# YOCO step with an S5 layer: transfers, sample columns and norm sums in another order around the first GLU

## What was changed

SyncE's list of work in the S5 loop is put in another order: the `TM` rows come ahead of the store of the part before, and in the last part the load of part 1 comes ahead of it too. The states `fin` and `hs` are stored by SyncE instead of ScalarE. All three pieces of `X` are loaded after the last piece of `Z` has landed, where the first piece was issued ahead of that load and the others right behind it. The sample columns of `Z` are split in two groups (six tiles, two tiles) instead of four. `states(q)` waits ahead of its first half for all of the outputs of the part before, where each half waited for its own. In the norms beside products, the sums of a column chunk and their spreading come one half product earlier.

```diff
@@ -450,20 +450,21 @@
             const(ptab[:], d["page_table"])
 
 
-            def load_x(n):
-                sp.dma_start(X[:, :, cs(n)], d["x_t"].rearrange("(k p) t -> p k t", p=P)[:, :, cs(n)]
-                             ).then_inc(x_in[n], 16)
-
             sp.wait_ge(s5_zero, 1)
             for q in range(PARTS):
-                if q:
-                    sp.wait_ge(s5_gelu, 8 * q)
-                    store_part(sp, q - 1)
                 sp.wait_ge(s5_kc, 2 * q + 2)
                 if q:
                     sp.wait_ge(s5_y, 8 * q)
                 for n in range(0, L, 2):
                     load_blocks(sp, n)
+                if q:
+                    sp.wait_ge(s5_gelu, 8 * q)
+                    if q == PARTS - 1:
+                        sp.wait_ge(z_out, ZN * (PARTS - 2))
+                        sp.wait_ge(s5_g, 2 * PARTS)
+                        sp.wait_ge(s5_k, 2 * PARTS)
+                        load_part(sp, 1)
+                    store_part(sp, q - 1)
                 if q == PARTS - 2:
                     sp.wait_ge(s5_h, 2 * (PARTS - 1))
                     for r in range(2):
@@ -472,9 +473,6 @@
                     sp.wait_ge(z_out, ZN)
                     load_part(sp, 0)
                 if q == PARTS - 1:
-                    sp.wait_ge(s5_g, 2 * PARTS)
-                    sp.wait_ge(s5_k, 2 * PARTS)
-                    load_part(sp, 1)
                     sp.wait_ge(z_out, ZN * (PARTS - 1))
                     load_part(sp, 2)
                     sp.wait_ge(t_in, 256 * PARTS)
@@ -484,13 +482,17 @@
                     sp.wait_ge(s5_gelu, 8 * PARTS)
                     store_part(sp, q)
                     sp.wait_ge(s5_fin, 1)
-                    load_x(0)
+                    sp.wait_ge(s5_vsc, PARTS)
+                    sp.dma_start(d["ssm_p"], fin[:]).then_inc(ssm_out, 16)
+                    sp.dma_start(d["ssm_s"], hs[:]).then_inc(ssm_out, 16)
 
             sp.wait_ge(z_out, ZN * PARTS)
             load_part(sp, 3)
 
-            for n in range(1, NC):
-                load_x(n)
+            sp.wait_ge(z_in[3], 48)
+            for n in range(NC):
+                sp.dma_start(X[:, :, cs(n)], d["x_t"].rearrange("(k p) t -> p k t", p=P)[:, :, cs(n)]
+                             ).then_inc(x_in[n], 16)
 
             def load_units(first, last):
                 with sp.Fori(0, (last - first) // 4) as b:
@@ -822,10 +824,9 @@
                 act.wait_ge(z_in[k // 2], 48)
                 a.activation(by_step(act_hi[:, k, 0:SEQ]), by_place(Z[:, k, 0:SEQ]), ACT.Copy).then_inc(z_hi, 1)
 
-            def z_samples(q):
-                act.wait_ge(z_in[q], 48)
-                ks = slice(KQ * q, KQ * q + KQ)
-                a.activation(act_hi[:, ks, SEQ:T], Z[:, ks, SEQ:T], ACT.Copy).then_inc(zs_hi, 1)
+            def z_samples(first, last):
+                act.wait_ge(z_in[2 if last <= 6 else 3], 48)
+                a.activation(act_hi[:, first:last, SEQ:T], Z[:, first:last, SEQ:T], ACT.Copy).then_inc(zs_hi, 1)
 
             def weight_high(u):
                 act.wait_ge(w_in[u], 16)
@@ -847,27 +848,21 @@
                     act.wait_ge(s5_y, 8 * (PARTS - 1))
                     for k in range(0, 2):
                         z_high(k)
-                    z_samples(0)
                 gelu(q, 0, 4)
                 if q == PARTS - 1:
                     for k in range(2, 4):
                         z_high(k)
-                    z_samples(1)
-                    act.wait_ge(s5_fin, 1)
-                    act.wait_ge(s5_vsc, PARTS)
-                    act.dma_start(d["ssm_p"], fin[:]).then_inc(ssm_out, 16)
-                    act.dma_start(d["ssm_s"], hs[:]).then_inc(ssm_out, 16)
                 gelu(q, 4, 8)
                 if q == PARTS - 1:
                     for k in range(4, 6):
                         z_high(k)
-                    z_samples(2)
+                    z_samples(0, 6)
                 if q + 1 < PARTS:
                     initial(q + 1)
                     kernel_rows(q + 1)
+            z_samples(6, KT)
             for k in range(6, KT):
                 z_high(k)
-            z_samples(3)
 
             def glu(m, n):
                 act.wait_ge(gl_ready, m * 3 + (n + 1))
@@ -1376,8 +1371,8 @@
 
                     cb, sb_ = (x[:, am].rearrange("p a i j -> p a (i j)") for x in (CB, SB))
                     g0, g1 = Vp[:, 0, am, :], Vp[:, 1, am, :]
-                    if q:
-                        dve.wait_ge(s5_y, 8 * (q - 1) + 4 * m + 4)
+                    if q and m == 0:
+                        dve.wait_ge(s5_y, 8 * q)
                     tt(H[:, 0, am, NS + 1:HW_], g0, cb, ALU.mult)
                     v_.scalar_tensor_tensor(E[:, 0, am, :], g1, -1.0, sb_, ALU.mult, ALU.mult)
                     tt(H[:, 1, am, NS + 1:HW_], g0, sb_, ALU.mult)
@@ -1444,34 +1439,32 @@
                 tt(by_step(act_lo[:, k, 0:SEQ]), by_place(Z[:, k, 0:SEQ]), by_step(act_hi[:, k, 0:SEQ].bitcast(F32)),
                    ALU.subtract).then_inc(z_lo, 1)
 
-            def z_samples(q):
-                dve.wait_ge(zs_hi, q + 1)
-                if q == PARTS - 1:
+            def z_samples(first, last):
+                dve.wait_ge(zs_hi, 1 if last <= 6 else 2)
+                if last == KT:
                     dve.wait_ge(ssm_out, 32)
-                ks = slice(KQ * q, KQ * q + KQ)
-                tt(act_lo[:, ks, SEQ:T], Z[:, ks, SEQ:T], act_hi[:, ks, SEQ:T].bitcast(F32), ALU.subtract).then_inc(zs_lo, 1)
+                tt(act_lo[:, first:last, SEQ:T], Z[:, first:last, SEQ:T], act_hi[:, first:last, SEQ:T].bitcast(F32),
+                   ALU.subtract).then_inc(zs_lo, 1)
 
             dve.wait_ge(s5_y, 8 * (PARTS - 1))
             for u in range(2):
                 dve.wait_ge(w_hi_done, u + 1)
                 tt(w_lo[:, u, :], w_raw[:, u, :], w_hi[:, u, :].bitcast(F32), ALU.subtract).then_inc(w_split, 1)
                 z_low(u)
-            z_samples(0)
+            z_samples(0, 6)
             for k in range(2, 6):
                 if k == 4:
                     dve.wait_ge(s5_y, 8 * PARTS)
                     dve.wait_ge(s5_fin, 1)
                 z_low(k)
-                if k % 2:
-                    z_samples(k // 2)
             lv = lamv[:].rearrange("p (a b) n -> p a b n", a=2)
             c.step(tt(lv[:, :, 0, :], lv[:, :, 0, :], lv[:, :, 1, :], ALU.mult))
             c.add(v_.tensor_scalar(gsub[:], gsub[:], 1.0 - LAM_INIT, None, ALU.mult))
             v_.reduce_sum(lamt[:, 0:2], lv[:, :, 0, :], axis=AXX).then_inc(lam_done, 1)
 
+            z_samples(6, KT)
             for k in range(6, KT):
                 z_low(k)
-            z_samples(3)
 
             def glu(m, n):
                 dve.wait_ge(gl_sig, m * 3 + (n + 1))
@@ -1747,8 +1740,8 @@
             def norm_beside(v, items):
 
                 return ({(1, 1): lambda: sums(v, 0, items[0]), (2, 1): lambda: spread(v, 0)},
-                        {(0, 0): lambda: sums(v, 1, items[1]), (1, 0): lambda: sums(v, 2, 24),
-                         (1, 1): lambda: spread(v, 1), (2, 1): lambda: spread(v, 2)})
+                        {(0, 0): lambda: sums(v, 1, items[1]), (0, 1): lambda: sums(v, 2, 24),
+                         (1, 0): lambda: spread(v, 1), (2, 0): lambda: spread(v, 2)})
 
             def dense(out, slot, n, rhs_hi, rhs_lo, first=False, arrive=None):
 
@@ -1928,9 +1921,8 @@
 
                 for k in range(6):
                     for n in range(NC):
-                        if n == 2 and k % 2 == 0:
-                            pe.wait_ge(zs_lo, k // 2 + 1)
                         if n == 2 and k == 0:
+                            pe.wait_ge(zs_lo, 1)
                             pe.wait_ge(s5_gelu, 8 * PARTS)
                         for x in range(2):
                             if n == 0:
@@ -1940,7 +1932,7 @@
                 pe.wait_ge(z_lo, KT)
                 for n in range(NC):
                     if n == 2:
-                        pe.wait_ge(zs_lo, PARTS)
+                        pe.wait_ge(zs_lo, 2)
                     for x in range(2):
                         for k in (6, 7):
                             last = product(n, x, k)
@@ -2073,7 +2065,7 @@
 
             pe.wait_ge(dn_added, DN0 + 264)
             first_pairs(U_KVQ, 1, kv_evicted, lambda s: 2 * s + 2, kv_ready,
-                        {(1, 0): lambda: sums(2, 0, 8), (1, 1): lambda: spread(2, 0), (2, 1): lambda: sums(2, 1, 16),
+                        {(0, 1): lambda: sums(2, 0, 8), (1, 1): lambda: spread(2, 0), (2, 1): lambda: sums(2, 1, 16),
                          (3, 1): lambda: spread(2, 1), (4, 1): lambda: sums(2, 2, 24), (5, 0): lambda: spread(2, 2)})
             for x in range(4, 3 * KT - 2, 2):
                 projections(x, 2 if x == KT else 0)
```

## The computation

```python
def s5_mixer(u, h0_re, h0_im, ...):
    ...                                # discretise, associative scan over the sequence
    y = (jnp.einsum("blgp,ghp->blgh", h_re, c_re.astype(f32))
         - jnp.einsum("blgp,ghp->blgh", h_im, c_im.astype(f32)))
    y = y.reshape(bsz, seqlen, D_MODEL) + d.astype(f32) * u.astype(f32)
    z = jax.nn.gelu(y).astype(u.dtype)
    out = (z @ w_ga) * jax.nn.sigmoid(z @ w_gb)
    return out, h_re[:, -1].astype(h0_re.dtype), h_im[:, -1].astype(h0_im.dtype)
...
        x = x + y
        x = x + swiglu(rmsnorm(x, p["ffn_norm"][layer]), ...)
```

## The kernel as it stood

| | before |
|---|---|
| time, median of 3 (us) | 2517.83 (2514.83 to 2518.04) |
| time of the profiled execution (us) | 2517.83 |
| its span (us) | 2516.0 |
| TensorE matmul busy (us, share) | 2438.6 (97%) |
| VectorE busy | 1229.0 (49%) |
| ScalarE busy | 534.8 (21%) |
| GpSimd busy | 647.4 (26%) |
| chain that ended last: TensorE's share | 86%, VectorE 8%, DMA 2%, issue 2%, SyncE's queue 1% |

### One profiled run, no edit

One profiled execution on the slowest core, in us unless ns is written; L12 is line 12 of the kernel. 1 busy time (PEld: TensorE's weight loads), 2 busy tenths in 40 slices (PEclk: granted clock), 3 DMA queues, 4 the chain that ended last, 5 costly groups with the idle time before them and its releaser, 6 DMA issues.

```text
span 2516.0 us, 41608 instructions
## 1 busy us (share of the span) xinstructions
PE 2438.6 (97%) x16854; PEld 2365.0 (94%) x16854; DVE 1229.0 (49%) x2150; ACT 534.8 (21%) x1107; POOL 647.4 (26%) x372
## 2 busy tenths in 40 slices
PE   7879999999999999999999899999999999999998
PEld 6879999999999999999999666689999999999998
DVE  9984244344433334365534577755333434333336
ACT  4442132000000000021100377732100000000003
POOL 0003332332233322332333000043323332333320
PEclk9989999999999999999999899999999999999999
DMA  3155111111111111112256454211111111111101
GB/s 120 28 142 169 51 34 51 51 44 41 51 51 51 46 39 51 51 43 93 85 175 186 135 147 131 68 34 51 42 43 51 51 37 48 51 51 51 41 28 68
DMA packets 95173, 174.82 MB, mean 69 GB/s; under 512 B 34714, under 2 KB 58778, under 8 KB 95010
## 3 DMA queue, kind: packets, MB, share of 16 engines
q1 hardware_dynamic: 85810, 156.31, 20.0%
q10 hardware_dynamic: 9200, 16.08, 2.0%
HBM read 148.54 MB, written 21.46 MB: 68 GB/s over the span
## 4 chain that ended last, share of the span: by engine, by line
PE 86%; DVE 8%; DMA 2%; issue 2%; SPq 1%; ACT 1%; POOL 0%; DVEq 0%; ACTq 0%; POOLq 0%
PE pair L1728 83%; PE pair L2148 1%; DMA kpg<-cache_k 1%; DVE nmx L1576 1%; PE pair L1891 1%; DVE Vp L1076 1%; DVE Vp L1373 0%; DVE wmix L1606 0%; PE pair L1899 0%; DVE G_im L1076 0%; DVE G_re L1076 0%; DVE G_t L1076 0%; DVE ublk L1076 0%; DVE kpg L1076 0%; DVE stok L1172 0%
## 5 line engine op out<-in xcount | busy, mean ns | idle before, releaser
L1728 PE MATMUL pair<-act_hi,w_hi 128*128 128x344 f32 x3264 | 1048.8, 321 | 3.5 <-DVE act_lo L1691 1.8
L1728 PE MATMUL pair<-act_hi,w_lo 128*128 128x344 f32 x3264 | 1042.2, 319 | 0.0
L1728 PE MATMUL pair<-act_lo,w_hi 128*128 128x344 f32 x3264 | 1041.7, 319 | 0.0
L1728 PEld LDWEIGHTS pair<-act_hi,w_hi 128*128 128x128 f32 x3264 | 614.7, 188 | 5.2 <-DVE act_lo L1691 2.0
L1728 PEld LDWEIGHTS pair<-act_hi,w_lo 128*128 128x128 f32 x3264 | 614.3, 188 | 0.0
L1728 PEld LDWEIGHTS pair<-act_lo,w_hi 128*128 128x128 f32 x3264 | 612.8, 188 | 0.9
L613 POOL CAST w_hi<-w_raw 128x1024 fp32r<-128x1024 f32 x178 | 197.0, 1107 | 1486.7 <-issue 682.2
L616 POOL TENSOR_TENSOR w_lo<-w_raw,w_hi 128x1024 fp32r<-128x1024 f32 x178 | 433.5, 2435 | 32.2 <-POOL w_hi L613 32.2
L1076 DVE TENSOR_TENSOR gate<-pair,R 128x344 f32<-128x344 f32 x132 | 68.1, 516 | 597.9 <-PE pair L1728 597.9
L1076 DVE TENSOR_TENSOR X<-X,pair 128x344 f32<-128x344 f32 x528 | 259.1, 510 | 188.8 <-PE pair L1728 188.6
L1728 PE MATMUL pair<-hid_lo,w_hi 128*128 128x344 f32 x1056 | 338.6, 321 | 0.0
(11 more groups left out here) (254 smaller groups left out, 1873.9 us busy)
## 6 DMA issues: line engine op xcount, KB each, us to landing
w_raw<-w SPq DMA_DIRECT2D x180, 512.0 KB, 3.3
kpg<-cache_k SPq DMA_DIRECT2D x16, 512.0 KB, 5.9
vpg<-cache_v SPq DMA_DIRECT2D x16, 512.0 KB, 7.0
qd<-qt SPq DMA_DIRECT2D x28, 256.0 KB, 5.4
ublk<-x_b SPq DMA_DIRECT2D x8, 576.0 KB, 8.2
X<-x_t SPq DMA_DIRECT2D x3, 1376.0 KB, 7.2
vt<-stage ACTq DMA_DIRECT2D x8, 516.0 KB, 6.3
z<-zblk SPq DMA_DIRECT2D x4, 1024.0 KB, 5.4
```

Source lines behind the costliest of these rows:

```text
L1728: return t_.matmul(out, lhsT, rhs, start=start, stop=stop)
```

## Forecast, written ahead of the run

The prediction took the start of the second GLU pair, behind the first 215 us, to set the end: a Toeplitz gain shrunk to 1 or 2 us, late X about 3.5 us later there; 2521.5 us, range 2514 to 2529.

## Timing with the edit

Slower: a run takes 0.64% more time than it did.

| | before | after |
|---|---|---|
| time, median (us) | 2516.33 (2513.43 to 2518.04) | 2531.51 (2529.99 to 2531.81) |
| ratio, with 95% interval | | 1.0064 (1.0049 to 1.0079) |
| span of the profiled execution (us) | 2516.0 | 2532.4 |
| TensorE matmul busy (us) | 2438.6 | 2446.2 |

The account below looks back on a forecast made before the run.

Parts of the forecast that it names:

- The earlier norm sums count as nothing: Norms beside products: the sums issued earlier were counted as nothing in the forecast.
- a stream almost without a gap: TensorE behind the first 215 us: moving the second GLU pair's start moves the end by the same amount.
- X is complete near 216, the first addition ends near 217, 3.5 us later: Ahead of the second GLU pair: X loaded after Z (in about 203) delays VectorE's first addition from 213.83.
- The 2.9 us gain at the Toeplitz rows shrinks to 1 or 2 us: Last S5 part: rows issued sooner shorten the 8.78 us wait, counted 2.6 us; the later store takes some back.
- output step 2: Last S5 part on TensorE: waits for a GELU held by the later store; expected near 182.5 us.
- the half clock might move behind the new wait: Last S5 part: eight matmuls at 2.18 us against 1.19 later, a clock loss that may stay behind the new wait.
- The merged sample columns: Sample columns of Z split in fewer groups: counted as nothing in the forecast.

## Afterwards

### Why the prediction was wrong

The prediction was 2521.5 us, at most 2529, no change or a slight loss; measured were 2531.5 against 2516.3. **The main cause is the new place of two norm sums on TensorE.** Moved alone into the kernel before, the sums and spreads cost 9.8 us (2525.14 against 2515.33 us; 5.0 to 10.8 by the interval); put back in the changed kernel they returned 7.8 us. The second cause is the late X, the residual input, whose load was put behind the last piece of Z: it returned 4.5 us when put back alone and 5.9 us on top of the sums. With both back the kernel took 2517.8 us, ratio 1.0006 (0.9996 to 1.0017).

**"The earlier norm sums count as nothing": this is the step that failed.** The prediction looked at the first 215 us, took TensorE's products behind them for a stream almost without a gap, and put the earlier places at nothing without a reason. But TensorE worked through its list in order: no product started in the waits in front of the two sums. In its old place each sum found its input ready; one dense product earlier (24 matmuls, 3.8 us) it did not, and every product behind it stood too. At the first SwiGLU the sums of the third chunk wait 1.8 us until ScalarE has taken the square root of the second chunk's sums: that ScalarE instruction stands behind eight `act_hi` of 3.88 us in all and a table load of 1.28 us. In the kernel before, that square root ended at 383.77 us and the sums started at 385.70, a slack of 1.9 us for a move of 3.8, and 3.8 less 1.9 gives 1.9 us, where 1.8 was measured. At the keys the sums of the first chunk wait 2.6 us for VectorE's eighth `acc` addition, a series of 9.4 us that ended where the old place of the sums was just late enough. In the kernel before, VectorE's additions there ran from 1125.50 to 1134.9 us and the sums stood at 1135.94, a slack of 1.1 us, and 3.8 less 1.1 gives 2.7 us, where 2.6 was measured. So both waits could be read from the trace of the kernel before. At the second SwiGLU the same move made no wait. The earlier sums bought nothing that the runs show: in the kernel before, TensorE had no wait at a spread.

**A wait costs about twice its length here.** The waits of 1.8 and 2.6 us cost 3.6 and 5.9 us, and the 3.9 us wait for X 6.5 us, as TensorE's granted clock stood at 0.50 behind each and rose back some microseconds later. The prediction had seen the half clock behind the 8.78 us wait for the Toeplitz rows, but put no clock loss into the sum for X. The Trainium skill, "TensorE: Matmul & The Clock Gate", Part 1, gives two states, 1.2 GHz when idle and 2.4 GHz when busy; this case's trace agrees on the two levels, with 0.50 and 1.00 in its rows.

**"X is complete near 216, the first addition ends near 217, 3.5 us later": right in kind, too small; this term was mis-sized.** VectorE's first result started at 219.51, not near 216, and its addition ended at 220.7. Z was in at 204.25, where 203 was expected, and the three pieces of X then took 15 us, where the prediction had counted 13, as three times 3.7 us and a start-up. The missing 2 us are about what other transfers took beside X: SyncE issued blocks of weights right behind it, from 207.59 us, and from 204.27 to 219.20 us the core moved 339 GB/s, some 5.1 MB, of which X is 4.2. That is an estimate; no run left the weights out. The second GLU pair started at 220.85 us instead of 214.19, right behind the end of the first addition, as the prediction had said it would. The lag of 9.3 us at the first spread behind the GLU is made of three parts: 2.8 us by which TensorE came later to the second pair anyway (the end of the S5 layer and the merged sample columns, below), 3.9 us of waiting for X, and 2.6 us lost at half clock, as the path from the start of the second pair to that spread took 161.61 us against 158.98 before. With X in its old order the last two parts went, and a wait of 1.0 us (0.2 with the sums back as well) for Z's last rows came. The Trainium skill, "DMA: Bandwidth & Descriptors", Rules for kernel authors, says to issue a DMA early and to wait on its semaphore late; the run with X in its old order agrees, 4.5 us better.

**"The 2.9 us gain at the Toeplitz rows shrinks to 1 or 2 us": the mechanism was right, the gain did not show.** The wait for the rows fell from 8.78 to 1.96 us. But the store pushed back behind them made GELU late, and TensorE waited 5.27 us for it and ran at half clock again, where the prediction put it: output step 2 started at 182.77 (forecast 182.5). The match to 0.3 us is in part luck, as in the three other kernels with the changed S5 layer that step started at 180.78, 182.66 and 184.77. The prediction said that the half clock might move behind the new wait, yet left it out of the sum: step 2 ran at half clock where before step 1 had, and the layer's last Toeplitz matmuls started at 190.82 against 189.14. A new wait of 2.75 us for the state rows `E`, which fits the stricter wait of the states though no run had that one alone, stood ahead of the Toeplitz rows; TensorE would have waited for these rows anyway. The 1.7 us by which the last Toeplitz matmuls came later are neither a settled loss nor a refuted gain: in the kernel with only the sums moved, whose S5 layer is that of before, the same matmuls started at 190.60, and with the changed S5 layer at 188.83, 190.27 and 192.73 in three other kernels.

**The merged sample columns** were counted as nothing too. TensorE waited 2.0 us for them in the first GLU pair, in every kernel with the merged form and in neither kernel without it, as its third column chunk now needs the samples of part 2. While X was late this was hidden in the wait for X.

**Given back later:** the lag was 18.8 us ahead of the attention and 16.4 behind it. The first score product started at 1406.33 before and 1424.87 after, 18.5 us apart; from there the granted clock was 0.67 and then 0.71 in two stretches of 10 us before, and 0.67 and then 0.98 after, so the stretch of half clock at the entry of the attention was shorter in the execution after. In the four other kernels the lag changed over the same piece by 1.3 and 0.3 us less and by 0.1 and 1.1 us more, so this is no settled gain of the change.

Left open: what the earlier Toeplitz rows, the merged samples, the stricter wait and the state stores are worth each. Together, with sums and X as before, they lie between 1 us faster and 4 us slower (2517.79 against 2515.33 us by the medians). Sums and spreads of the norms were always moved together; the two waits stand in front of sums, none in front of a spread.

### What to carry to other kernels

Where a small matmul is slipped between large ones on an engine that works in order, an earlier place is worth something only if someone waits for its result, and it is safe only by the slack of its input: read when the input's last producer ends and subtract. Price a new wait of TensorE at the wait plus the slow stretch behind it, here about twice the wait. A transfer put behind another on the critical path must be counted from the time at which the first has landed, with the transfers that are issued right behind it and share its rate.

### What the runs showed of the hardware

TensorE's clock fell behind waits as short as 1.8 us in otherwise dense products: after the 1.8 us wait at 391 us the granted clock was 0.61 from 394 to 398 us, after the 2.6 us wait it was 0.51 for 7 us, while the 2.0 us wait in the first GLU pair, at 194 us, left it at 1.00 in the stretches behind it (195 to 197 and 197 to 200 us). So a short wait does not always cost clock. During the waits of 1.8 and 2.6 us the granted clock still read 1.00 (391 to 393 and 1146 to 1148 us), and it fell as the work began again; in the 3.9 us wait for X it fell within the wait (0.83 from 219 to 220 us, 0.50 from 220 us on). With only the sums moved, the 1.8 and 2.6 us waits cost 3.6 and 5.9 us again, to 0.1 us the same as with the whole change; with X back alone they cost 3.6 and 4.4.
